# The last part of a decoder layer: one embedding product moved, one gate product split, squares in parts, fewer clearings of semaphores

### Which function is being tuned?

```python
    h = h + mix @ w_out[i]
    h = h + conv_ffn(rms_norm(h, norm_ffn_g[i]), ffn_w_up[i], ffn_conv_w[i],
                     ffn_conv_b[i], ffn_w_down[i])
    gate = jax.nn.sigmoid(rms_norm(h, norm_ple_g[i]) @ ple_w_gate[i])
    h = h + gate * (p[i] @ ple_w_proj[i])
return rms_norm(h, final_norm_g)
# rms_norm(x, g) = x * rsqrt(mean(x * x) + EPS) * g
# per core: h is 256 x 1024, p is 256 x 256
```

### What was edited?

Six things change in code, all but the last in the last stage.

1. The fourth embedding piece is computed behind the transposes, and its copy out of PSUM follows the copies of the transposes.
2. The first gate piece waits for the split of the turned h bank by bank.
3. The fourth gate piece is computed as two pieces of 256 columns, the second in another bank (`GATED`).
4. The first tile is squared, scaled and stored between the gate pieces. The second tile's squares are summed in three parts (512, 256 and 256 columns), and ScalarE computes a square root that nobody reads (`warm`) between the last sigmoid and the last square.
5. The second tile's output is scaled and stored in two halves, the left by ScalarE (after VectorE has multiplied it by the gain) and the right by VectorE.
6. The stages `att`, `ffn` and `tail` no longer clear their semaphores; `mixers` and `whole` clear them with their own (`ends_with`).

```diff
-    def __init__(self, nc, name):
-        self.nc, self.name, self.stack, self.semaphores = nc, name, ExitStack(), []
+    def __init__(self, nc, name, ends_with=None):
+        self.nc, self.name, self.stack, self.semaphores, self.ends_with = nc, name, ExitStack(), [], ends_with
     def __enter__(self):
         return self
     def __exit__(self, *a):
         self.stack.__exit__(*a)
-        if self.semaphores and a[0] is None:
+        if self.ends_with is not None:
+            self.ends_with.semaphores += self.semaphores
+        elif self.semaphores and a[0] is None:
             self.nc.clear_and_free_semaphores(self.semaphores)
             self.nc.all_engine_barrier()
...
+        part_mean, warm = st.sb("part_mean", [P, 2]), st.sb("warm", [P, 1])
+        GATED = ((0, 0, BANK), (0, BANK, BANK), (1, 0, BANK), (1, BANK, BANK // 2), (1, BANK + BANK // 2, BANK // 2))
+        gate_bank = [*up_bank, sum_bank[0]]
...
-            for t in range(TILES):
-                sp.wait_ge(result_ready, t + 1)
-                sp.dma_start(out[t * P:(t + 1) * P, :], gated[:, t]).then_inc(stored, DMA)
-            sp.wait_ge(stored, TILES * DMA)
+            sp.wait_ge(result_ready, 1)
+            sp.dma_start(out[0:P, :], gated[:, 0]).then_inc(stored, DMA)
+            sp.wait_ge(left_ready, 1)
+            sp.dma_start(out[P:OWN, 0:BANK], gated[:, 1, 0:BANK]).then_inc(stored, DMA)
+            sp.wait_ge(result_ready, 2)
+            sp.dma_start(out[P:OWN, BANK:D], gated[:, 1, BANK:D]).then_inc(stored, DMA)
+            sp.wait_ge(stored, 3 * DMA)
-            def square(src, n, t, done):
+            def square(src, sum_of, done):
-                nc.scalar.activation(squares, src, ACT.Square, scale=D ** -0.5, accum_out=mean[:, n, t:t + 1]).then_inc(mean_ready, 1)
+                nc.scalar.activation(squares[:, 0:src.shape[1]], src, ACT.Square, scale=D ** -0.5, accum_out=sum_of).then_inc(mean_ready, 1)
...
-            for n in range(TILES * HALVES):
+            def keep_embedded(n):
                 t, half = divmod(n, HALVES)
                 act.wait_ge(embedded, n + 1)
                 nc.scalar.copy(embed[:, t, half * BANK:(half + 1) * BANK], up_bank[n][:, :]).then_inc(embed_kept, 1)
+            def sigmoid(n):
+                t, at, width = GATED[n]
+                act.wait_ge(gate_done, n + 1)
+                nc.scalar.activation(y[:, t, at:at + width], gate_bank[n][:, 0:width], ACT.Sigmoid, scale=rstd[:, 0, t:t + 1]).then_inc(sigmoid_ready, 1)
+            for n in range(TILES * HALVES - 1):
+                keep_embedded(n)
             for n in range(KC // 2):
                 act.wait_ge(h2_turned, n + 1)
                 nc.scalar.copy(turned_hi[:, 2 * n:2 * n + 2], sum_bank[n].rearrange("p (k t) -> p k t", k=2)).then_inc(t_hi_ready, 1)
+            keep_embedded(TILES * HALVES - 1)
             for t in range(TILES):
-                square(h1[:, t + 1], 0, t, t)
+                square(h1[:, t + 1], mean[:, 0, t:t + 1], t)
             act.wait_ge(eps_added, 1)
             nc.scalar.activation(rms[:, 0], mean[:, 0], ACT.Sqrt).then_inc(rms_ready, 1)
             act.wait_ge(rstd_ready, 1)
-            for n in range(TILES * HALVES):
-                t, half = divmod(n, HALVES)
-                act.wait_ge(gate_done, n + 1)
-                nc.scalar.activation(y[:, t, half * BANK:(half + 1) * BANK], up_bank[n][:, :], ACT.Sigmoid, scale=rstd[:, 0, t:t + 1]).then_inc(sigmoid_ready, 1)
-            for t in range(TILES):
-                act.wait_ge(y_ready, (t + 1) * HALVES)
-                square(y[:, t], 1, t, TILES + t)
-                act.wait_ge(eps_added, 2 + t)
-                nc.scalar.activation(rms[:, 1, t:t + 1], mean[:, 1, t:t + 1], ACT.Sqrt).then_inc(rms_ready, 1)
+            sigmoid(0)
+            sigmoid(1)
+            act.wait_ge(y_ready, 2)
+            square(y[:, 0], mean[:, 1, 0:1], 2)
+            act.wait_ge(eps_added, 2)
+            nc.scalar.activation(rms[:, 1, 0:1], mean[:, 1, 0:1], ACT.Sqrt).then_inc(rms_ready, 1)
+            sigmoid(2)
+            act.wait_ge(y_ready, 3)
+            square(y[:, 1, 0:BANK], part_mean[:, 0:1], 3)
+            sigmoid(3)
+            act.wait_ge(y_ready, 4)
+            square(y[:, 1, BANK:BANK + BANK // 2], part_mean[:, 1:2], 4)
+            sigmoid(4)
+            nc.scalar.activation(warm[:, :], mean[:, 0, 0:1], ACT.Sqrt)
+            act.wait_ge(y_ready, 5)
+            square(y[:, 1, BANK + BANK // 2:D], mean[:, 1, 1:2], 5)
+            act.wait_ge(eps_added, 4)
+            nc.scalar.activation(rms[:, 1, 1:2], mean[:, 1, 1:2], ACT.Sqrt).then_inc(rms_ready, 1)
+            act.wait_ge(rstd_ready, 3)
+            act.wait_ge(with_gain, 1)
+            nc.scalar.activation(gated[:, 1, 0:BANK], gated[:, 1, 0:BANK], ACT.Copy, scale=rstd[:, 1, 1:2]).then_inc(left_ready, 1)
         @block.vector
         def _(dve):
...
-            def add_eps(n, t0, t1, means, count):
+            def invert(n, t0, t1, count):
+                dve.wait_ge(rms_ready, count)
+                nc.vector.reciprocal(rstd[:, n, t0:t1], rms[:, n, t0:t1]).then_inc(rstd_ready, 1)
+            def add_eps(n, t0, t1, means):
-                dve.wait_ge(rms_ready, count)
-                nc.vector.reciprocal(rstd[:, n, t0:t1], rms[:, n, t0:t1]).then_inc(rstd_ready, 1)
-                dve.wait_ge(rstd_ready, count)
...
-            add_eps(0, 0, TILES, TILES, 1)
-            for n in range(TILES * HALVES):
-                t, half = divmod(n, HALVES)
-                cols = slice(half * BANK, (half + 1) * BANK)
+            add_eps(0, 0, TILES, 2)
+            invert(0, 0, TILES, 1)
+            def gate_and_add(n):
+                t, at, width = GATED[n]
+                cols = slice(at, at + width)
                 dve.wait_ge(sigmoid_ready, n + 1)
-                dve.wait_ge(embed_kept, n + 1)
+                dve.wait_ge(embed_kept, min(n + 1, TILES * HALVES))
                 nc.vector.tensor_tensor(y[:, t, cols], y[:, t, cols], embed[:, t, cols], ALU.mult).then_inc(multiplied, 1)
                 dve.wait_ge(multiplied, n + 1)
                 nc.vector.tensor_tensor(y[:, t, cols], y[:, t, cols], h1[:, t + 1, cols], ALU.add).then_inc(y_ready, 1)
-            for t in range(TILES):
-                add_eps(1, t, t + 1, TILES + 1 + t, 2 + t)
-                nc.vector.scalar_tensor_tensor(gated[:, t], y[:, t], rstd[:, 1, t:t + 1], g_out[:, :], ALU.mult, ALU.mult).then_inc(result_ready, 1)
+            gate_and_add(0)
+            gate_and_add(1)
+            add_eps(1, 0, 1, 3)
+            invert(1, 0, 1, 2)
+            dve.wait_ge(rstd_ready, 2)
+            nc.vector.scalar_tensor_tensor(gated[:, 0], y[:, 0], rstd[:, 1, 0:1], g_out[:, :], ALU.mult, ALU.mult).then_inc(result_ready, 1)
+            gate_and_add(2)
+            dve.wait_ge(y_ready, 3)
+            nc.vector.tensor_tensor(gated[:, 1, 0:BANK], y[:, 1, 0:BANK], g_out[:, 0:BANK], ALU.mult).then_inc(with_gain, 1)
+            gate_and_add(3)
+            dve.wait_ge(mean_ready, 5)
+            nc.vector.scalar_tensor_tensor(part_mean[:, 0:1], part_mean[:, 0:1], EPS, part_mean[:, 1:2], ALU.add, ALU.add).then_inc(eps_added, 1)
+            gate_and_add(4)
+            dve.wait_ge(eps_added, 3)
+            dve.wait_ge(mean_ready, 6)
+            nc.vector.tensor_tensor(mean[:, 1, 1:2], mean[:, 1, 1:2], part_mean[:, 0:1], ALU.add).then_inc(eps_added, 1)
+            invert(1, 1, 2, 3)
+            dve.wait_ge(rstd_ready, 3)
+            nc.vector.scalar_tensor_tensor(gated[:, 1, BANK:D], y[:, 1, BANK:D], rstd[:, 1, 1:2], g_out[:, BANK:D], ALU.mult, ALU.mult).then_inc(result_ready, 1)
         @block.tensor
         def _(pe):
...
                     up_product(f)
                 if f >= LAG:
                     down_product(f - LAG)
-            pe.wait_ge(proj_lo_ready, 2)
-            for n in range(TILES * HALVES):
+            def embed_product(n):
                 t, half = divmod(n, HALVES)
                 for k in range(PC):
                     mm = three_passes(pe, up_bank[n][:, :], [a[:, k, t * P:(t + 1) * P] for a in (p_hi, p_lo)],
                                       [a[:, k, half * BANK:(half + 1) * BANK] for a in (proj_hi, proj_lo)], k == 0, k == PC - 1)
                 mm.then_inc(embedded, 1)
+            pe.wait_ge(proj_lo_ready, 2)
+            for n in range(TILES * HALVES - 1):
+                embed_product(n)
             pe.wait_ge(h2_ready, TILES * HALVES)
             for k in range(KC):
                 for t in range(TILES):
                     mm = pe.transpose(sum_bank[k // 2][:, (k % 2) * OWN + t * P:(k % 2) * OWN + (t + 1) * P], h1[:, t + 1, k * P:(k + 1) * P], ident[:, :])
                 if k % 2:
                     mm.then_inc(h2_turned, 1)
-            pe.wait_ge(t_lo_ready, KC // 2)
+            embed_product(TILES * HALVES - 1)
             pe.wait_ge(gate_lo_ready, KC)
-            for n in range(TILES * HALVES):
```

(28 more changed lines are left out.)

### Where does the old version spend its time?

How to read it: one execution, slowest core, us unless ns; L and a number is a source line. 1 busy time by engine, 2 the same in 40 slices (tenths; PEclk the granted TensorE clock), 3 DMA queues, 4 the chain that set the end, 5 groups by cost and what they waited for, 6 DMA issues and landing times. The chain is left out here.

```text
span 695.8 us, 10952 instructions; the slowest of 8 cores (688.3 to 695.8 us)
## 1 busy us (share of the span) xinstructions
PE 641.7 (92%) x4067; PEld 542.4 (78%) x4067; DVE 478.3 (69%) x1085; ACT 335.2 (48%) x645; POOL 16.8 (2%) x22
## 2 busy tenths in 40 slices
PE   4999999998999999998999749969999999999993
PEld 4887888887887777877856327769999999999772
DVE  4899975978944986277632857768878777976323
ACT  5773313334353422234534865538566556654332
POOL 1000300000000000101000000000000000000000
PEclk9999999999999999999999658989999999999997
DMA  7853253513475233755704639527555565551001
GB/s 196 269 166 90 68 170 126 166 53 113 132 198 143 62 101 82 209 142 138 233 4 74 216 63 301 192 67 252 212 217 222 223 218 222 194 194 56 1 0 61
DMA packets 49739, 101.70 MB, mean 146 GB/s; under 512 B 16343, under 2 KB 23063, under 8 KB 46534
## 3 DMA queue, kind: packets, MB, share of 16 engines
q1 hardware_dynamic: 49686, 101.00, 46.2%
HBM read 92.03 MB, written 10.76 MB: 148 GB/s over the span
## 5 line engine op out<-in xcount | busy, mean ns | idle before, releaser
L92 PE MATMUL ffn_bank<-tail_x_hi,tail_up_hi 128*128 128x258 f32 x352 | 100.5, 286 | 1.4 <-PEq L63 1.4
L94 PE MATMUL ffn_bank<-tail_x_hi,tail_up_lo 128*128 128x258 f32 x352 | 100.3, 285 | 0.0
L93 PE MATMUL ffn_bank<-tail_x_lo,tail_up_hi 128*128 128x258 f32 x352 | 100.0, 284 | 0.0
L967 ACT CAST proj_x_hi<-proj_x_raw 128x512 fp32r<-128x512 f32 (+1 forms) x72 | 43.5, 606 | 104.9 <-DMA proj_x_raw<-in_x_by_residue 53.2
L1109 DVE TENSOR_TENSOR proj_x_lo<-proj_x_raw,proj_x_hi 128x512 fp32r<-128x512 f32 (+1 forms) x72 | 48.5, 674 | 55.8 <-ACT proj_x_hi L967 42.2
L92 PE MATMUL proj_bank<-proj_x_hi,proj_w_hi 128*128 128x512 f32 (+1 forms) x160 | 62.3, 389 | 9.2 <-DVE proj_x_lo L1109 9.2
L2128 DVE TENSOR_TENSOR tail_up_lo<-tail_up_lo_raw,tail_up_hi 128x2048 fp32r<-128x2048 f32 x22 | 50.4, 2290 | 28.9 <-ACT tail_up_hi L2124 28.9
L92 PEld LDWEIGHTS ffn_bank<-tail_x_hi,tail_up_hi 128*128 128x128 f32 x352 | 67.7, 192 | 2.3 <-issue 1.6
L93 PEld LDWEIGHTS ffn_bank<-tail_x_lo,tail_up_hi 128*128 128x128 f32 x352 | 67.9, 193 | 0.7
L94 PEld LDWEIGHTS ffn_bank<-tail_x_hi,tail_up_lo 128*128 128x128 f32 x352 | 67.4, 192 | 0.0
L94 PE MATMUL proj_bank<-proj_x_hi,proj_w_lo 128*128 128x512 f32 (+1 forms) x160 | 59.5, 372 | 0.0
(11 more groups left out here) (368 smaller groups left out, 1495.9 us busy)
## 6 DMA issues: line engine op xcount, KB each, us to landing
tail_up_lo_raw<-in_ffn_w_up SPq DMA_DIRECT2D x22, 1024.0 KB, 6.7
ffn_down_lo_raw<-in_ffn_w_down SPq DMA_DIRECT2D x22, 512.0 KB, 3.5
proj_x_raw<-in_x_by_residue SPq DMA_DIRECT2D x32, 256.0 KB, 2.9
proj_x_raw<-in_x_by_token SPq DMA_DIRECT2D x32, 256.0 KB, 3.0
proj_w_raw<-in_w_in SPq DMA_DIRECT2D x24, 256.0 KB, 4.0
value_rows<-proj_v_rows SPq DMA_DIRECT2D x16, 256.0 KB, 5.1
att_v_far<-value_rows SPq DMA_DIRECT2D x1, 4096.0 KB
whole_w_out<-in_w_out SPq DMA_DIRECT2D x8, 512.0 KB, 9.6
```

What stands on the lines that cost most here:

```text
L92: pe.matmul(out, left[0], right[0], start=first, stop=False)
L93: pe.matmul(out, left[0], right[1], start=False, stop=False)
L94: return pe.matmul(out, left[1], right[0], start=False, stop=last)
L967: nc.scalar.copy(x_hi[:, slot, 0:width], x_raw[:, slot, 0:width]).then_inc(x_hi_ready, 1)
```

### How fast was the old version?

| | before |
|---|---|
| median of 3 runs | 700.53 us (698.04 to 740.72) |
| the profiled execution: its own time / span of its slowest core | 697.56 us / 695.8 us |
| spans of the eight cores | 688.3 to 695.8 us |
| busy, share of the span | PE 92%, DVE 69%, ACT 48% |
| busy us in 666 to 676 / 676 to 687 / 687 to 696 us, PE | 10.00 / 8.13 / 0.00 |
| the same, DVE | 2.77 / 2.83 / 2.96 |
| the same, ACT | 2.67 / 3.51 / 1.64 |
| distance from one start to the next, passes of 512 columns at 655 to 684 us | 0.23 us |
| the same, passes of 258 columns at 631 to 636 us | 0.12 us |

### What happened to the run time?

New time over old: 0.992, so faster.

| | before | after |
|---|---|---|
| median of 5 runs | 700.53 us (697.74 to 740.72) | 693.57 us (693.14 to 694.62) |
| the profiled execution: its own time / span | 697.56 / 695.8 us | 694.62 / 692.6 us |
| spans of the eight cores | 688.3 to 695.8 us | 683.7 to 692.6 us |

The ratio is 0.992, with a 95% interval of 0.9892 to 0.9948. That is a gain of 5.6 us at 700 us (3.6 to 7.6): clearly faster, by less than 2%. The ratio leaves out one disturbed execution before, that of 740.72 us.

A forecast was written before the change was run, and what follows sets the result against it. TensorE bounds the kernel up to 684 us, then one chain through ScalarE, VectorE, store and clearings. Gap 1.9, chain and store 1.8, clearings 1.5 sum to 5.2 us (0.7%): 695.3 us, between 691.5 and 699.0.

The forecast's parts named there:

- TensorE's idle time of 1.93 us ahead of the gate product goes, 1.4 of it by the moved piece: Between transposes and first gate pass: six moved embedding passes fill 1.4 us, first gate piece needs one bank; 1.9 us off.
- The passes of 256 columns cost what the passes of 512 did: Last gate piece on TensorE: two pieces of 256 columns cost what one of 512 did, passes 0.12 us apart.
- the danger that the weight loads of 190 ns would bound them: The 48 short gate passes: bound by weight loads instead of 0.12 us, 3.4 us more, one condition for 702 us.
- ScalarE's full queue makes the last sigmoid 0.8 us late: Last gate pieces: third piece's square and fourth's sigmoid follow each other through VectorE, so the last sigmoid starts 0.8 us late.
- The chain from the last product to the end of the last scaling shrinks by 1.2 us: Last sigmoid's start to last scaling's end: about 5.4 us in place of 6.6, by earlier first tile, hidden load, smaller operations.
- A last store of half the size saves 0.6 us: Kernel's end, behind the last scaling: 0.6 us less for a last store of half the size.
- Each clearing costs 0.5 us, three go: Semaphore clearings where stages end, attention's among them: 0.5 us estimated for each of three that go, 1.5 us.

### Why was the prediction right, and which of its terms were not?

The kernel went from 700.53 to 693.57 us, a ratio of 0.992 (0.9892 to 0.9948). The prediction was 695.3 us, 0.7% faster and within 2%. The main cause is what it named: nothing was taken off the 22 us of gate products, and 5.8 us went from the waits and the serial chain around them. Measured on each core from ScalarE's first copy of an embedding piece to the end, that stretch fell from 41.47 to 35.69 us.

By cause, from kernels that had one part undone or done alone:

| what | us |
|---|---|
| gap ahead of the gate product: waits bank by bank and the moved embedding piece | 2.07 |
| two of three clearings at the end removed | 1.23 |
| the first tile finished between the gate pieces, together with the table loaded early | 1.31 |
| the second tile in pieces (0.2 of it the halves of the last gate piece) | 1.03 |

They add up to 5.64. The remaining 0.15 us lies between the first gate pass and the last sigmoid, which stood 22.11 us apart before and 21.96 with the last piece whole: the first gate piece took 5.6 us behind the idle time and 5.44 without it.

Step by step:

- *TensorE's idle time of 1.93 us ahead of the gate product goes, 1.4 of it by the moved piece.* The size was right (2.07), the division was not. With the piece put back in front and the waits bank by bank kept, 1.70 us still went; with the piece moved and the old wait for all four banks, 1.36 went. The first bank is split 0.23 us after the last transpose ends, so the waits by bank nearly close the gap alone, and the move adds 0.37 us to them.
- *The passes of 256 columns cost what the passes of 512 did.* This held nearly. They follow each other 0.120 us apart, and the danger that the weight loads of 190 ns would bound them did not come about. But two of them take 0.240 us, one of 512 columns 0.227, and over 48 passes the last sigmoid starts 0.31 us later for it. The figures of the prediction, 48 times 0.12 against 24 times 0.23 us, already gave 0.24 us, which it put at nothing.
- *ScalarE's full queue makes the last sigmoid 0.8 us late.* This failed. The queue did make sigmoids late, the third by 0.7 us and the fourth by 0.6 against the end of their products, but the last one waited 0.30 us for TensorE and none for its queue. The table load ahead of the third sigmoid began 1.29 us before that sigmoid (678.44 us), while the third piece's last passes were still running; begun at the end of that product, near 679.0 us, it would have made the last sigmoid about 0.3 us late (an estimate from these rows).
- *The chain from the last product to the end of the last scaling shrinks by 1.2 us.* This was mis-sized: it shrank by 2.70 us, from 6.57 to 3.87. Of the 1.5 us that were missing 0.8 are the lateness above; for the rest the prediction gives no sum of rows. Behind the sigmoid, multiply and add take 0.42 us each in place of 0.69, the square 0.40 in place of 1.04, and the scaling 0.75 in place of 1.28. Halving a piece saves less than half: 0.69 us for 512 columns and 0.42 for 256 leave, by estimate, 0.15 us that does not shrink with the width. The Trainium skill, on the page VectorE: DVE Perf Modes (The TRN2 errata), says that operations that read SBUF pay a fixed extra cost for each instruction, and these two durations agree with it. The prediction also left out a wait on VectorE. Before, the second tile's squares were summed at 688.45 us, but VectorE was scaling the first tile and came to them 0.39 us later; with the first tile done earlier and the second still whole this wait is 0.03 us. One core before:

```profile
core 5 of [0, 1, 2, 3, 4, 5, 6, 7], span 695.8 us
687.64 1.28 DVE L2376 SCALAR_TENSOR_TENSOR tail_up_lo_raw<-tail_up_lo_raw,ffn_rstd,tail_g_out 128x1024 f32<-128x1024 f32 x1
688.26 0.19 ACT L2228 ACTIVATION_READ_ACCUMULATOR tail_up_hi_raw<-tail_up_lo_raw 128x1 f32 x1
688.84 0.15 DVE L2313 TENSOR_SCALAR ffn_mean<-ffn_mean 128x1 f32<-128x1 f32 x1
```

- *A last store of half the size saves 0.6 us.* This failed: it saved nothing. The kernel before with only the clearings changed, and so with whole stores, needs 3.84 to 3.86 us from the last scaling to the end, the changed kernel 3.88. Both halves are ready together, so 512 KB still leave at the end.
- *Each clearing costs 0.5 us, three go.* At the end it was 0.61 each. For the one where attention ends no size could be shown: the gap there varies by more than 1 us from core to core.

For the tail the prediction added up to 4.7 us (5.2 with the 0.5 of attention's clearing), and 5.8 were measured: 1.5 too little for the chain, 0.6 too much for the store, 0.2 too little each for the gap and for the clearings, and 0.16 by which the last sigmoid now starts later behind the first gate pass. That the total came so near is in part luck: these errors partly cancel, and the 0.5 us of attention's clearing, which the forecast of 5.2 also counts, is shown by no run. The median fell by 6.96 us because that of the kernel before, 700.53 us, lies above the mean of its runs without the one of 740.72 us, 699.4; the mean of the five runs after is 693.8, which gives 5.6 us.

### What carries over to other kernels?

At the end of a kernel, follow the chain behind the last product operation by operation. Move what belongs to earlier tiles ahead of that product, and let a table load run beside another engine's work: together these gave 1.31 us, cutting the last tile into pieces 1.03. A consumer that takes its input bank by bank should also wait bank by bank; that removed 1.70 us, nearly the 2.07 us that moving other work into the gap and the waits removed together. Nested stages that end at the same place should clear their semaphores once: each further clearing with its wait for all engines cost 0.61 us here.

### What did the runs show of the hardware that was not expected?

Behind TensorE's idle time of 1.93 us some cores lost more than that. On cores 0 and 6 of the kernel before, and on 2 of the 8 cores with only the clearings changed, which keeps that idle time, the time from the first gate pass to the last sigmoid is 23.7 us in place of 22.1. Busy times by stretch on core 0 of the kernel before (PE is the first engine, PEclk the granted clock):

```profile
core 0 of [0, 1, 2, 3, 4, 5, 6, 7], span 689.4 us
core 0: us, PE busy (x) PEld busy (x) DVE busy (x) ACT busy (x) POOL busy (x), PEclk, DMA share, GB/s
652.00:656.00 4.00, 2.07 (x9) 1.69 (x9) 2.07 (x5) 3.95 (x7) 0.00 (x0) 0.93 0.00 0
656.00:660.00 4.00, 4.00 (x13) 3.13 (x12) 0.17 (x1) 0.58 (x2) 0.00 (x0) 0.64 0.00 0
660.00:664.00 4.00, 4.00 (x19) 3.31 (x18) 0.53 (x1) 1.97 (x2) 0.00 (x0) 1.00 0.00 0
```

The first gate pass starts at 653.95 us, behind the idle time. At 655.45 us the distance between passes goes from 0.23 to 0.43 us, the lower level of the clock (1.2 GHz; the granted clock of the second stretch is 0.64), and some eight passes later it is back; eight times 0.20 us is the 1.6 us. In five kernels with an idle time of 0 to 0.23 us there, and in the one with 0.56 us, 48 cores in all, none shows it. So on 4 of the 16 cores with the old gap the kernels without it are faster by 3.7 us in this stretch and not by 2.1; in the profiled execution before these were not the slowest cores. Whether the gap brings the lower clock about, or only lets it fall there, was not tried by itself.

The 1.28 us of a table load could also start before what the next function waits for: ahead of the third gate piece's sigmoid it began at 678.44 us, while the last pass of that piece began at 678.59. Ahead of the first piece's sigmoid it began only when that piece was done (668.18 us). Why the two differ was not tried.
